# A conv/pool mixer with grouped experts: the long convolution's sums kept in PSUM, mixing on two banks, a close on three engines, and the entry LayerNorm's weight and bias on GpSimd

**Profiler page.** One profiled execution on the slowest core, in us unless ns is written; L12 is line 12 of the kernel. 1 busy time (PEld: TensorE's weight loads), 2 busy tenths in 40 slices (PEclk: granted clock), 3 DMA queues, 4 the chain that ended last, 5 costly groups with the idle time before them and its releaser, 6 DMA issues.

```text
span 1867.8 us, 22431 instructions
## 1 busy us (share of the span) xinstructions
PE 1557.9 (83%) x6596; PEld 1178.2 (63%) x6597; DVE 1292.7 (69%) x1761; ACT 738.3 (40%) x795; POOL 719.0 (38%) x428
## 2 busy tenths in 40 slices
PE   2995999999989955940399999999999999999910
PEld 2884764875567533430287878787888787877810
DVE  4699579978983897345066956668743666688869
ACT  2321211221111011130166866578654576687700
POOL 4560413362380130215444635455433454553500
PEclk9998999999999976965599999999999999999965
DMA  6975651753174312013369996779944777799963
GB/s 223 365 280 229 231 194 46 255 176 132 56 248 147 135 47 89 23 68 136 79 205 312 329 323 215 252 264 367 380 151 132 257 260 263 278 365 379 331 250 135
DMA packets 132521, 401.87 MB, mean 215 GB/s; under 512 B 9584, under 2 KB 11120, under 8 KB 123632
## 3 DMA queue, kind: packets, MB, share of 16 engines
q1 hardware_dynamic: 110544, 324.20, 46.7%
q0 software_dynamic: 14992, 51.45, 11.1%
q10 hardware_dynamic: 6944, 25.69, 3.4%
HBM read 323.13 MB, written 78.71 MB: 215 GB/s over the span
## 4 chain that ended last, share of the span: by engine, by line
PE 56%; DVE 25%; DMA 6%; POOL 5%; issue 5%; ACT 1%; ACTq 0%; DVEq 0%; SPq 0%; POOLq 0%
DVE cb L947 10%; PE bank L625 7%; PE bank L623 7%; PE bank L624 7%; PE bank L530 6%; PE bank L660 4%; PE bank L495 4%; PE bank L497 4%; PE bank L496 4%; PE bank L661 4%; PE bank L665 4%; DMA piece<-in_w_down 2%; POOL token_lists L1339 2%; POOL ubuf L1278 2%; DVE w_lo L1182 2%
## 5 line engine op out<-in xcount | busy, mean ns | idle before, releaser
L1182 DVE TENSOR_TENSOR w_lo<-piece,w_hi 128x2048 fp32r<-128x2048 f32 x192 | 426.0, 2284 | 2.1 <-ACT w_hi L842 1.8
L842 ACT ACTIVATE w_hi<-piece 128x2048 fp32r<-128x2048 f32 x192 | 361.6, 1911 | 22.7 <-DMA piece<-in_w_down 15.7
L623 PE MATMUL bank<-w_hi,xT_hi 128*128 128x512 f32 x736 | 287.8, 391 | 1.9 <-DVE xT_lo L1186 1.9
L625 PE MATMUL bank<-w_hi,xT_lo 128*128 128x512 f32 x736 | 287.7, 391 | 0.0
L624 PE MATMUL bank<-w_lo,xT_hi 128*128 128x512 f32 x736 | 287.6, 391 | 0.0
L947 DVE SCALAR_TENSOR_TENSOR cb<-vbuf,par,cb 128x512 f32<-128x512 f32 x360 | 286.5, 870 | 0.0
L530 PE MATMUL bank<-wout,yT 128*128 128x512 f32 x512 | 225.0, 599 | 13.3 <-issue 13.3
L495 PE MATMUL bank<-hT_hi,wsp 128*128 128x512 f32 x544 | 218.1, 401 | 9.0 <-ACT raw L692 8.3
L497 PE MATMUL bank<-hT_hi,wsp 128*128 128x512 f32 x544 | 213.2, 392 | 0.0
L496 PE MATMUL bank<-hT_lo,wsp 128*128 128x512 f32 x544 | 212.9, 391 | 0.0
L530 PEld LDWEIGHTS bank<-wout,yT 128*128 128x128 f32 x512 | 97.7, 192 | 132.4 <-issue 132.2
(11 more groups left out here) (178 smaller groups left out, 2358.2 us busy)
## 6 DMA issues: line engine op xcount, KB each, us to landing
piece<-in_w_gate SPq DMA_DIRECT2D x64, 1024.0 KB, 8.1
piece<-in_w_up SPq DMA_DIRECT2D x64, 1024.0 KB, 11.2
piece<-in_w_down SPq DMA_DIRECT2D x64, 1024.0 KB, 13.1
wsp<-w_in_split SPq DMA_DIRECT2D x51, 1024.0 KB, 5.5
w_in_split<-wsp SPq DMA_DIRECT2D x17, 1024.0 KB, 5.1
res<-in_w_in SPq DMA_DIRECT2D x17, 512.0 KB, 8.3
xin<-in_x SPq DMA_DIRECT2D x16, 512.0 KB, 6.2
h_scratch<-xin ACTq DMA_DIRECT2D x16, 512.0 KB, 6.7
```

Of the source, the lines that this page charges most:

```text
L623: T.matmul(bank, lhs_hi, rhs_hi, start=start, stop=False)
L625: return T.matmul(bank, lhs_lo, rhs_hi, start=False, stop=stop)
L842: A.activation(w_hi[p][:], piece[p][:], ACT.Copy).then_inc(S["w_hi_done"], 1)
L1182: V.tensor_tensor(w_lo[p][:], piece[p][:], w_hi[p][:].bitcast(F32), ALU.subtract).then_inc(S["w_lo_done"], 1)
```

**Timings so far.**

| | before |
|---|---|
| median of three runs | 1870.32 us |
| profiled execution / its span | 1869.77 us / 1867.8 us |
| PE busy | 1557.9 us (83%) |
| DVE busy | 1292.7 us (69%) |
| ACT / POOL busy | 738.3 / 719.0 us |
| taps, `cb` from `vbuf`, `cb` (DVE L947) | 360 of 128x512, 286.5 us, mean 870 ns |
| mixing's addition, `res` from `res`, PSUM bank (DVE L1029), 0 to 760 us | 26 of 128x512, mean 677 ns |
| `res` from `res`, `rowp` (POOL L1287) | 16 of 128x1024, 42.0 us, mean 2627 ns |
| weight of the entry LayerNorm (DVE L926) | 16 of 128x1024, 25.1 us, mean 1624 ns |
| share of the chain that ended last | PE 56%, DVE 25%, of it taps 10% |

**Reference program.**

```python
h = layer_norm(x, ln_in_g, ln_in_b)                       # x: (1, 2048, 1024) float32
z = h @ w_in                                              # 2176 columns
a_gate_b, a_gate_c, a_val, b_val, b_gate, p_in = split(z) # 384, 384, 384, 384, 384, 256
y_a = a_gate_b * causal_depthwise_conv(a_gate_c * a_val, conv_a_w)        # width 3
v = causal_depthwise_conv(b_val * sigmoid(b_gate), conv_b_w) + conv_b_b   # width 31
y_b = silu(layer_norm(v, ln_conv_g, ln_conv_b))
y_c = multiscale_pool(p_in, pool_w, pool_scale)           # windows 2, 4, 8, 16
h = layer_norm(ALPHA * h + concat([y_a, y_b, y_c]) @ w_out, ln_mix_g, ln_mix_b)
expert_idx, gates = shared_router(h, router_w, router_b)  # best of 8 groups, top 2 of its 4 experts
f = grouped_moe(h, expert_idx, gates, w_gate, w_up, w_down)   # 32 SwiGLU experts
h = layer_norm(ALPHA * h + f, ln_ffn_g, ln_ffn_b)
```

**Modification.** The sums of the long convolution go to PSUM banks 5 to 7; only the last tap writes `cb`. Mixing has banks 3 and 4 instead of four banks, and mean and variance share bank 3. The transposes of rows use the projection's banks 0 and 1. VectorE takes each half of a mixing tile by itself, with taps ahead of each. The last chunk's tiles come in the order pool, gates, b, a, and 14 of its 31 taps are done ahead of the pool windows. GpSimd multiplies with the entry LayerNorm's weight in chunks 2 to 4, where VectorE did. In the closing LayerNorm ScalarE normalises into PSUM, VectorE multiplies by the weight, and GpSimd adds the bias for 13 of 16 tiles.

```diff
-TAPS_FIRST = (4, 17)
-TAPS_MIX = ((2, 5, 8, 9, 11), (2, 5, 8, 9, 11), (6, 12, 17, 21, 25))
+TAPS_FIRST = (4, 14)
+TAPS_EARLY = (0, 0, 0, 14)
+TAPS_MIX = (None, (1, 2, 4, 6, 8, 10, 11, 13), (1, 2, 4, 6, 8, 10, 11, 13), (16, 18, 20, 22, 25, 27, 29, 31))
+MEAN_AT = (None, 9, 7, 5)
+VAR_AT = (None, 11, 10, 7)
...
+POOL_TILES = 13
...
+Z_LAST = Z_POOL + Z_GATE + Z_B + Z_A
+Z_ORDER = (Z_FIRST, Z_NEXT, Z_NEXT, Z_LAST)
+FIRST_KIND = ("b", "a", "a", "b")
...
+    def x_bank(c, j):
+        return j % 2
+    def route_bank(c, half):
+        return (2, 4)[half] if c < 2 else half
+    MIX, ACC, MEAN, VAR = 3, 5, 3, 3
...
             def projection(c, m):
...
+                if m < 2:
+                    pe.wait_ge(S["tA_free"], X_FILL[c] + KD // 2)
+                    pe.wait_ge(S["tB_free"], X_FILL[c] + KD // 2)
...
-                    if m == 0:
-                        pe.wait_ge(S[("tA_free", "tB_free")[k % 2]], X_FILL[c] + k // 2 + 1)
...
-                wait(pe, "mix_taken", (c * TPC + i - 2) * 2 + half + 1)
-                bank = psum[4 + 2 * (i % 2) + half]
+                wait(pe, "mix_taken", (c * TPC + i - 1) * 2 + half + 1)
+                bank = psum[MIX + half]
...
-                    if m == 9:
+                    if m == MEAN_AT[c]:
                         channel_mean(c - 1)
-                    if m == 11:
+                    if m == VAR_AT[c]:
                         channel_variance(c - 1)
...
+            for i in range(NT):                                       # ScalarE, the close
+                act.wait_ge(S["f_stat"], GROUP_OF[i] + 1)
+                if i >= 4:
+                    act.wait_ge(S["f_scaled"], 2 * (i - 3))
+                for half in range(2):
+                    A.activation(psum[2 * (i % 4) + half][:], fx[:, i, half * 512:(half + 1) * 512], ACT.Identity,
+                                 bias=frs[:, 1, i:i + 1], scale=frs[:, 0, i:i + 1]).then_inc(S["f_norm"], 1)
...
             def conv_b(c, taps):
...
+                        acc = psum[ACC + t][:]
                         if j == 0:
-                            ch.open(V.tensor_scalar(cb[:, t, :], src, w, par_col(CBB0 + t), ALU.mult, ALU.add))
+                            ch.open(V.tensor_scalar(acc, src, w, par_col(CBB0 + t), ALU.mult, ALU.add))
+                        elif j < KB - 1:
+                            ch.until(ch.n - TA + 1)
+                            ch.open(V.scalar_tensor_tensor(acc, src, w, acc, ALU.mult, ALU.add))
                         else:
-                            ch.until(ch.n - TA + 1 if j < KB - 1 else ch.n - TA + 1 + t)
-                            tap = V.scalar_tensor_tensor(cb[:, t, :], src, w, cb[:, t, :], ALU.mult, ALU.add)
...
+                            wait(dve, "y_done", c * TA)
+                            ch.until(ch.n - TA + 1 + t)
+                            V.scalar_tensor_tensor(cb[:, t, :], src, w, acc, ALU.mult, ALU.add).then_inc(S["conv_b_done"], 1)
...
+                taps, done = TAPS_MIX[c], TAPS_EARLY[c]
+                conv_b(c, range(done))
                 pool_windows(c)
...
+                    for half in range(2):
+                        conv_b(c, range(done, taps[2 * i + half]))
+                        done = taps[2 * i + half]
+                        mix_take(c - 1, i, half)
                     mix_stats(c - 1, i)
...
+            def weigh(tiles):                                         # VectorE, the close
                 for i in tiles:
+                    for half in range(2):
+                        cols = slice(half * 512, (half + 1) * 512)
+                        bank = psum[2 * (i % 4) + half][:]
+                        dve.wait_ge(S["f_norm"], 2 * i + half + 1)
+                        V.tensor_tensor(fx[:, i, cols] if i < POOL_TILES else bank, bank, frow[:, 0, cols], ALU.mult).then_inc(S["f_scaled"], 1)
...
+            for g, tiles in enumerate(FINAL_GROUPS):
                 row_stats(tiles)
+                if g > 0:
+                    weigh(FINAL_GROUPS[g - 1])
+            weigh(FINAL_GROUPS[-1])
...
             def affine_in(c, i):                                      # GpSimd
+                if c > 0:
+                    pool.wait_ge(S["norm1"], c * TPC + i + 1)
+                    Q.tensor_tensor(xin[:, i, :], xin[:, i, :], rowp[:, 0, :], ALU.mult).then_inc(S["scaled1"], 1)
                 pool.wait_ge(S["scaled1"], c * TPC + i + 1)
                 Q.tensor_tensor(xin[:, i, :], xin[:, i, :], rowp[:, 1, :], ALU.add).then_inc(S["h_ready"], 1)
...
+            for i in range(POOL_TILES):                               # GpSimd, the close
+                pool.wait_ge(S["f_scaled"], 2 * i + 2)
+                Q.tensor_tensor(fx[:, i, :], fx[:, i, :], frow[:, 1, :], ALU.add).then_inc(S["f_out"], 1)
```

More of the change, by code:

```diff
@@ L62 @@
 FINAL_GROUPS = ((0, 1), (2, 3), (4, 5, 6, 7), (8, 9, 10, 11), (12, 13, 14, 15))
+GROUP_OF = [g for g, tiles in enumerate(FINAL_GROUPS) for _ in tiles]
+POOL_TILES = 13
 RSQRT_SEED = float(0x5F3759DF)
@@ L130 @@
 Z_NEXT = Z_POOL + Z_A + Z_B + Z_GATE
+Z_LAST = Z_POOL + Z_GATE + Z_B + Z_A
+Z_ORDER = (Z_FIRST, Z_NEXT, Z_NEXT, Z_LAST)
+FIRST_KIND = ("b", "a", "a", "b")
 def z_tile(c, m):
-    return (Z_FIRST if c == 0 else Z_NEXT)[m]
+    return Z_ORDER[c][m]
 def pair_number(c, kind, t):
-    return t + (TA if (kind == "a") == (c == 0) else 0)
+    return t + (0 if kind == FIRST_KIND[c] else TA)
 def after_z(c, kind, t, second=0):
-    order = Z_FIRST if c == 0 else Z_NEXT
-    return c * NZ + [z[:3] for z in order].index((kind, t, second)) + 1
+    return c * NZ + [z[:3] for z in Z_ORDER[c]].index((kind, t, second)) + 1
 def ring_loads(g):
@@ L196, in program @@
     onesd = ma("onesd", [P, P])
-    bst = ma("bst", [P, 12])
+    bst = ma("bst", [P, 24])
     mv = ma("mv", [P, 2, TPC, 2])
@@ L288, in program @@
         "yp_ready", "ysb_done", "idx_copied", "gated", "experts_done",
-        "f_scaled", "f_out", "f_steps", "o_st",
+        "f_stat", "f_norm", "f_scaled", "f_out", "f_last", "f_steps", "o_st",
     ] + [f"{n}{s}" for n in ("win_ld", "split_st") for s in range(RING)] + [f"raw_ld{r}" for r in range(RAW)] + [
@@ L344, in h2T_of, with pool_bank @@
         return dp[:].rearrange("p a (k n) -> p (a k) n", n=P) if c < 2 else xin[:, i, :].rearrange("p (k n) -> p k n", k=KD)
+    def x_bank(c, j):
+        return j % 2
+    def route_bank(c, half):
+        return (2, 4)[half] if c < 2 else half
     def logits_bank(c):
-        return 7 if c < 2 else 0
+        return 2
+    def pool_bank(c, t):
+        return 2 if t == 0 else ((c + 1) * NZ + 1) % 2
+    MIX, ACC, MEAN, VAR = 3, 5, 3, 3
     def par_col(base, n=1):
@@ L466, in _ @@
             for i in range(NT):
-                sp.wait_ge(S["f_out"], i + 1)
+                if i < POOL_TILES:
+                    sp.wait_ge(S["f_out"], i + 1)
+                else:
+                    sp.wait_ge(S["f_last"], 2 * (i - POOL_TILES + 1))
                 sp.dma_start(out[i * P:(i + 1) * P, :], fx[:, i, :]).then_inc(S["o_st"], 16)
@@ L475, in x_transposes @@
                 pe.wait_ge(S["h_ready"], (c + 1) * TPC)
+                wait(pe, "z_evac", c * NZ)
+                if c == 1:
+                    pe.wait_ge(S["yc_done"], TP)
                 for j in js:
@@ L479, in x_transposes @@
                     for i in range(TPC):
-                        last = T.transpose(psum[2 + j % 2][:, i * P:(i + 1) * P], xin[:, i, j * P:(j + 1) * P], ident)
+                        last = T.transpose(psum[x_bank(c, j)][:, i * P:(i + 1) * P], xin[:, i, j * P:(j + 1) * P], ident)
                     last.then_inc(S[ready], 1)
@@ L490, in projection @@
                 wait(pe, "z_evac", g - 1)
+                if m < 2:
+                    pe.wait_ge(S["tA_free"], X_FILL[c] + KD // 2)
+                    pe.wait_ge(S["tB_free"], X_FILL[c] + KD // 2)
+                if m == 1 and c > 0:
+                    pe.wait_ge(S["yc_done"], c * TP)
                 hi, lo, bank = wsp[s][:, 0], wsp[s][:, 1], psum[g % 2][:]
                 for k in range(KD):
-                    if m == 0:
-                        pe.wait_ge(S[("tA_free", "tB_free")[k % 2]], X_FILL[c] + k // 2 + 1)
                     T.matmul(bank, hi[:, k, :], hT_hi[:, k, :], start=(k == 0), stop=False)
@@ L501, in channel_mean @@
                 pe.wait_ge(S["conv_b_done"], (c + 1) * TA)
-                pe.wait_ge(S["yc_done"], (c + 1) * TP)
+                wait(pe, "mix_taken", c * TPC * 2)
                 for t in range(TA):
-                    last = T.matmul(psum[4][:], onesd[:], cb[:, t, :], start=(t == 0), stop=(t == TA - 1))
+                    last = T.matmul(psum[MEAN][:], onesd[:], cb[:, t, :], start=(t == 0), stop=(t == TA - 1))
                 last.then_inc(S["mean_ready"], 1)
@@ L509, in channel_variance @@
                 for t in range(TA):
-                    last = T.matmul(psum[5][:], onesd[:], sq[:, t, :], start=(t == 0), stop=(t == TA - 1))
```

(109 more changed lines are left out.)

19 lines of the change are left out of this document (4 added, 15 removed).

**After the run.** The kernel now needs 1.4% less time.

The changed kernel takes 1844.84 us (median of four runs, 1841.99 to 1848.32), against 1871.34 us for the kernel before on the same chip (median of four runs, 1869.31 to 1874.15): a ratio of 0.9858, 95% interval 0.9836 to 0.988, so 26.5 us shorter. The forecast was 1816 us, 1794 to 1840. The profiled executions, 1841.99 and 1869.77 us, have spans of 1840.0 and 1867.8 us.

What follows compares the result with a forecast made beforehand. It took TensorE to bound the middle chunks and VectorE's long convolution the last. Last chunk -28, first boundary -8, middle chunks -4 and close -14 made -54 us together, giving 1816 us, range 1794 to 1840.

Steps and rivals of the forecast that it cites:

- The forecast's reading: Long convolution: VectorE and GpSimd exclude each other when VectorE reads two SBUF operands; PSUM sums keep taps near 0.67 us.
- The forecast's way to a slower end: Taps: reading and writing PSUM costs 1.05 us instead of 0.67, about 140 us more VectorE work, about 1945 us total.
- the last mixing moves with the taps' end: End of the mixer: the last mixing, begun at 741.93 us, moves with the last chunk's earlier end, -28 us.
- the last chunk: Last chunk: b products near 580 us, then taps, pool windows and statistics end near 686 us against 714, -28 us.
- the first boundary: First boundary: 6.84 us of weight multiplications leave VectorE and three taps (6 us) move behind transposes' low halves; net -8 us.
- the middle chunks: Middle chunks: only -4 us, as TensorE is nearly full and the earlier mean can wait for the taps.
- the earlier mean can wait for the taps: Middle chunks: the mean, placed earlier, may wait for taps; given with TensorE's fullness as reason for only -4 us.
- TensorE's fullness: Middle chunks: TensorE bounds them and is nearly full, one reason given for only -4 us.
- the pool windows: Last chunk, between the first 14 taps and the last 51: the pool windows take about 22 us.
- the last 51 taps with their four statistics blocks: End of the last chunk: 51 taps take 34 us and four statistics blocks 22, ending near 686 us.
- The close: Closing LayerNorm: 32 passes of 1.20 us become 16 plus 3, -15.6 us, with 2 given back; -14 us.
- 2 for waits: Closing LayerNorm: 2 us given back to the wait for ScalarE and the new small operation.

**Why the forecast was right in direction and missed by 29 us.**

The change was forecast to take 54 us off, to 1816 us; it took 26.5 us off, 1871.34 to 1844.84.

**The main cause of the gain: the convolution's sums in PSUM.** With these sums put back in SBUF and everything else of the change kept, the kernel took 1888.52 us, 43.7 us more, and was slower than the kernel before. The forecast's reading, that VectorE and GpSimd hold each other up when VectorE reads two SBUF operands, is right: in that kernel six taps took 8.24 us beside a GpSimd operation and 4.05 us without. In the changed kernel all 348 PSUM taps took 736 to 757 ns. The Trainium skill, page "SBUF — State Buffer", section "Summary: rules for kernel authors", says of that pairing that the second one to issue "fully blocks". The trace of before agrees, with one 128x512 product of GpSimd at 34.8 us beside some 50 back-to-back taps of 742 ns, against a median of 1.3 us; so the product was held over many taps, and the taps not at all. The forecast's way to a slower end, PSUM taps of 1.05 us, a price that no row of the trace had given, did not occur.

**The step that failed most: "the last mixing moves with the taps' end".** The forecast's sum had three terms ahead of the last mixing: 28 us for the last chunk, 8 for the first boundary (up to the first channel mean) and 4 for the middle chunks. So the last taps were to end 40 us earlier, and the last mixing was to begin 40 us earlier with them. The taps did end 38.5 us earlier (714.5 to 676.0), but the last mixing began only 17.4 us earlier (741.9 to 724.5). The forecast carried over the 27.5 us that lay between the two before; in the changed kernel they became 48.5. These 21.1 us are most of the gap between forecast and measurement.

What the runs showed in its place is TensorE's program order. Before, all four tiles of the previous chunk's routing stood ahead of the last channel mean. Their last logits ended at 714.60 us and the last tap at 714.47, so a second path, from the last mixed row tile through ScalarE and the routing, ended together with the taps: the 30 taps behind that row tile could get quicker without the mean starting any earlier. The change left two of the four tiles there:

```diff
             for i in range(TPC):
                 route_transposes(NC - 2, i)
                 route_logits(NC - 2, i)
-            channel_mean(NC - 1)
+                if i == 1:
+                    channel_mean(NC - 1)
```

Now the taps end first, the first tile's logits wait until ScalarE has normalised the last mixed row tile (from 679.96 us on), and the mean starts at 692.46, 16.5 us behind the last tap; two more routed tiles and the variance follow. The forecast never asked what TensorE would be doing at 676 us. With the mean ahead of the routing the last mixing began at 712.64 us and the kernel took 1827.39 us.

**The middle chunks: forecast -4, measured +7.5.** The first mean came 5.6 us earlier than before, but chunk 3's mixing began 1.9 us later. The change places the means of the third and fourth chunks behind projections 7 and 5 of 17 instead of 9, and there TensorE stood idle 6.9 and 12.1 us for the last tap, where it had waited 3.3 us in all before. The forecast named this wait ("the earlier mean can wait for the taps") and did not price it: it took TensorE's fullness for safety, though TensorE works in order and pays every such wait in full. It paid more than that: behind the two waits the granted clock was 0.64 and 0.56, and the six matmuls of a mean took 4.39 and 5.16 us instead of 2.58 at 1.00. With the means behind projections 9 and 7 both waits vanished, and the kernel took 1825.8 us.

**That the taps' end came out right was luck.** By the forecast's sum the last chunk's taps would begin near 568 us (580 less the 12 of the earlier terms) and end near 674; they began at 587.6 and ended at 676.0. The late start was nearly made good by two terms priced too high: the pool windows took 9.7 us and not 22, and the last 51 taps with their four statistics blocks 50.9 us and not 56. In the kernel before, the pool windows of that chunk had taken 8.7 us. It fits that the kernel with both losses taken away, the last mean ahead of the routing and the middle means later, took 1809.47 us: 35.4 us less than the changed kernel, more than the forecast had been short of.

**The first boundary: forecast -8, measured -5.6, and the reason given for part of it was wrong.** Moving the weight multiplications from VectorE to GpSimd bought nothing here. With them back on VectorE the first mean came 6.1 us earlier still, since three of them stand ahead of the last split of a `w_in` tile in GpSimd's queue; that kernel took 1837.23 us, 7.6 less than the changed kernel, but the intervals of the two ratios touch. With the sums back in SBUF the first mean came at 218.44 us, no earlier than before (218.11), so the boundary's gain hangs on the PSUM sums. The shorter run of taps ahead of the transposes was not tried by itself.

**The close: forecast -14, measured -11.6.** VectorE's work was sized well: from its first statistics to its last operation it takes 57.2 us instead of 72.4, 15.2 less, against the forecast's 15.6 for passes less 2 for waits. But the span ends 6.7 us after VectorE's last operation (1833.3 to 1840.0) instead of 3.1 (1864.7 to 1867.8): GpSimd's last addition ended at 1833.05 us, and SyncE stores the tiles in order, so the stores of the last four tiles were issued behind it. With the old close in the changed kernel it took 1854.6 us.

In the traces the span became 27.8 us shorter where 54 were forecast. The 26.2 us between them are 21.1 from the last tap to the last mixing, 1.5 at the taps' end, 2.4 in the close and 1.2 in router and experts.

**What to carry to other kernels.**

When VectorE and GpSimd both work on SBUF, give VectorE's accumulating operations a PSUM destination: here a tap cost no more (747 ns against a quiet 742), and GpSimd's products beside the taps took 1.64 us at most, where one had taken 34.8. Then follow the freed engine to the next one that works in program order: a quicker producer is worth only what the consumer's queue lets through, so ask at the new time of each result what the consumer will be doing. A queue with slack on average can still carry one item that others wait for; look at what stands behind the work that is to be moved there.

**What the runs showed of the hardware beyond what was expected.**

The exclusion moved with the change, and did not vanish. Two groups of VectorE's operations that still read two SBUF tiles got slower in the changed kernel:

```profile
L1009 DVE SCALAR_TENSOR_TENSOR yT<-ubuf,par,yT 128x512 f32<-128x512 f32 x24 | 24.8, 1100 | 0.0
...
L1063 DVE TENSOR_TENSOR yT<-cb,yT 128x512 f32<-128x512 f32 x12 | 14.1, 1224 | 0.1
```

Before, they took 739 and 688 ns each, so 15 us more were spent in them (24.8 - 16.2 + 14.1 - 7.6). The timeline shows what one of them met. Six operations of L1009 took 8.26 us from 498.90 us on, and 4.05 us in the last chunk with GpSimd quiet. GpSimd's part of the first stretch:

```profile
500.88 2.93 POOL L1333 TENSOR_TENSOR res<-res,rowp 128x1024 f32<-128x1024 f32 x1 [9.22 <-ACT res L770]
503.88 2.71 POOL L1335 TENSOR_TENSOR res<-res,rowp 128x1024 f32<-128x1024 f32 x1
```

It is the LayerNorm work on the last mixed row tile, and the same two operations stand beside the slow six of the chunk before, at 323.31 us.

The routing ahead of the last mean was also dear for its clock. TensorE had stood idle 6.32 us up to 682.27 us; the 16 logits matmuls at 688.87 then took 3.59 us, at a granted clock of 0.50, the 1.2 GHz level. At 555.33 us, behind busy projections and at a granted clock of 1.00, the 2.4 GHz level, the same 16 took 1.71 us. Windows of both places (the third number from the end is the granted clock):

```profile
555.00:557.10 2.10, 2.10 (x19) 2.06 (x18) 0.00 (x0) 0.62 (x2) 0.99 (x1) 1.00 0.38 70
688.80:692.50 3.70, 3.63 (x17) 3.66 (x18) 0.00 (x0) 0.00 (x1) 0.00 (x0) 0.50 0.71 283
```
